# A decoder block on one core: five column pairs take a fourth seven-product step

## The diff under test

Five pairs (1, 2, 5, 10, 11) take step 5 as a fourth seven-product step, between steps 4 and 6. The forms grow from three steps to four. The sums of step 5 go to a buffer of their own; for steps 5 and 6 the weights are rounded before the sums, TensorE takes the products that need no sums first, and `t_hi` waits for the high products of the step before, no longer for all of them. Buffers move to make room; among others, the raw late forms now lie partly where `late_t_hi` of pair 3 is written, so ScalarE waits there for `late_form_lo`. A scratch area of dynamic DMA shrinks to 1024 bytes.

```diff
-FRONT_S = (((2, 4, 6),) * 3 + ((4, 6),) + ((2, 4, 6),) * 2 + ((4, 6),) * 2 + ((2, 4, 6),) * 4 + ((4, 6),) * 4)
+MORE_S = (2, 4, 5, 6)
+FRONT_S = ((2, 4, 6),) + (MORE_S,) * 2 + ((4, 6), (2, 4, 6), MORE_S) + ((4, 6),) * 2 + ((2, 4, 6),) * 2 + (MORE_S,) * 2 + ((4, 6),) * 4
...
-FORM_STEPS_X = (2, 4, 6)
+FORM_STEPS_X = (2, 4, 6, 5)
+FORM_STEPS_Y = (4, 6)
...
-        late_pick = at("late_pick", [P, 3, 2, SEQ], F32, R3)
-        late_form_raw = at("late_form_raw", [P, 3, 4, P], F32, R3 + 6144)
-        late_forms = (at("late_form_hi", [P, 3, 4, P], F32R, R3 + 18432),
-                      at("late_form_lo", [P, 3, 4, P], F32R, R3 + 24576))
+        LATE_LO = Z + 2 * AT + 12288 + 2688
+        late_pick = at("late_pick", [P, 4, 2, SEQ], F32, LATE_LO)
+        late_form_raw = at("late_form_raw", [P, 4, 4, P], F32, R3 + 4096)
+        late_forms = (at("late_form_hi", [P, 4, 4, P], F32R, R3 + 18432),
+                      at("late_form_lo", [P, 4, 4, P], F32R, LATE_LO))
...
+        more_t_raw = at("more_t_raw", [P, 3, COLS], F32, s + 2688 + 8192)
...
+        def follows_s(p, j):
+
+            return j in FRONT_S[p] and j - 1 in FRONT_S[p]
+
+        def raw_of(p, j):
+
+            return more_t_raw if follows_s(p, j) and not follows_s(p, j - 1) else t_pair[p][2]
...
                     act.wait_ge(t_step, turns * T_STEPS + T_STEPS)
+                    if follows_s(p, j):
+                        split(Chunk(FRONT_AT[p] + j))
                     if turns > 0:
-                        act.wait_ge(lo_used, front_s_before(p, j).count(1))
-                    hi, _, raw = t_pair[p]
+                        act.wait_ge(hi_used, front_s_before(p, j).count(1))
+                        act.wait_ge(t_lo_done, turns)
+                    if p == FRONT and j == FRONT_S[p][0]:
+                        act.wait_ge(x_form_lo_done, 2)
+                    hi, raw = t_pair[p][0], raw_of(p, j)
                     copy(hi[:], raw[:].rearrange("p u n -> p (u n)")).then_inc(t_hi_done, 1)
-                split(Chunk(FRONT_AT[p] + j))
+                if not follows_s(p, j):
+                    split(Chunk(FRONT_AT[p] + j))
...
                 if turns > 0:
-                    dve.wait_ge(t_lo_done, turns)
+                    dve.wait_ge(t_lo_done, turns - follows_s(p, j))
...
+                    if follows_s(p, j):
+                        split(Chunk(FRONT_AT[p] + j))
                     dve.wait_ge(t_hi_done, turns + 1)
+                    if turns > 0:
+                        dve.wait_ge(lo_used, front_s_before(p, j).count(1))
                     V.tensor_tensor(lo[:], raw[:].rearrange("p u n -> p (u n)"), hi[:].bitcast(F32),
                                     ALU.subtract).then_inc(t_lo_done, 1)
...
+                if follows_s(p, j):
+                    parts = sorted(parts, key=lambda part: part[2] >= 4)
                 begun = set()
                 for name, t, u in parts:
+                    if follows_s(p, j) and u >= 4:
+                        pe.wait_ge(t_hi_done, front_turns(p, j) + 1)
...
                 for n, (name, t, u) in enumerate(parts):
+                    if follows_s(p, j) and u >= 4:
+                        pe.wait_ge(t_lo_done, front_turns(p, j) + 1)
```

More of the change, by code:

```diff
@@ L252, in hybrid_block @@
         t_raw_x = at("t_raw_x", [P, 3, COLS], F32, R2 + AT + 8192)
[L253 to L256, removed]
+        x_pick = at("x_pick", [P, 4, 2, SEQ], F32, R2 + AT + 8192)
+        x_form_raw = at("x_form_raw", [P, 4, 4, P], F32, R2 + 6144)
+        x_form_hi = at("x_form_hi", [P, 4, 4, P], F32R, R3 + AT)
+        x_form_lo = at("x_form_lo", [P, 4, 4, P], F32R, R3 + AT + 8192)
         c_x = at("c_x", [P, 2, RT, COLS], F32, Z + VX + 8192)
@@ L325, in hybrid_block @@
         ss_y = at("ss_y", [P, RT, NB + 1], F32, s + 2592)
-        assert s + 2632 <= nc.sbuf_usable_end, (s + 2632, nc.sbuf_usable_end)
+        more_t_raw = at("more_t_raw", [P, 3, COLS], F32, s + 2688 + 8192)
+        SPARE = s + 2688
+        assert SPARE == LATE_LO
+        assert SPARE + 8192 + 6144 <= nc.sbuf_usable_end, (SPARE, nc.sbuf_usable_end)
         A_IN, WK, INT, EMC = 0, 2, 3, 4
@@ L610, in late_x_forms @@
                 steps = lambda t: t[:].bitcast(F32).rearrange("p (g k) t -> p g k t", g=4)[:, 1:4, 0:2, :]
-                nc.gpsimd.tensor_tensor(out=late_pick[:], in0=steps(xT_hi), in1=steps(xT_lo),
+                nc.gpsimd.tensor_tensor(out=late_pick[:, 0:3], in0=steps(xT_hi), in1=steps(xT_lo),
                                         op=ALU.add).then_inc(late_form_step, 1)
-                pool.wait_ge(late_form_step, 1)
+                own = slice(2 * FORM_STEPS_X[3], 2 * FORM_STEPS_X[3] + 2)
+                nc.gpsimd.tensor_tensor(out=late_pick[:, 3], in0=xT_hi[:, own, :].bitcast(F32),
+                                        in1=xT_lo[:, own, :].bitcast(F32), op=ALU.add).then_inc(late_form_step, 1)
+                pool.wait_ge(late_form_step, 2)
                 for n in range(2):
@@ L617, in late_x_forms @@
                                             op=ALU.subtract).then_inc(late_form_step, 1)
-                pool.wait_ge(late_form_step, 3)
+                pool.wait_ge(late_form_step, 4)
                 nc.gpsimd.tensor_tensor(out=late_form_raw[:, :, 2, :], in0=late_form_raw[:, :, 1, :],
                                         in1=late_pick[:, :, 0, 0:P], op=ALU.subtract).then_inc(late_form_step, 1)
-                pool.wait_ge(late_form_step, 4)
+                pool.wait_ge(late_form_step, 5)
                 nc.gpsimd.tensor_tensor(out=late_form_raw[:, :, 3, :], in0=late_form_raw[:, :, 2, :],
@@ L916, in _ @@
                         act.wait_ge(h_squared, RT * H)
-                        act.wait_ge(late_form_step, 5)
+                        act.wait_ge(late_form_step, 6)
                         copy(late_forms[0][:], late_form_raw[:]).then_inc(x_form_hi_done, 1)
@@ L1239, in front_sums @@
                     dve.wait_ge(h1_done, 2 * NB)
-                sums_of(chunk, turns, t_pair[p][2])
+                sums_of(chunk, turns, raw_of(p, j))
             def front_split(p, j):
@@ L1245, in front_split @@
                     turns = front_turns(p, j)
-                    hi, lo, raw = t_pair[p]
+                    hi, lo, raw = t_pair[p][0], t_pair[p][1], raw_of(p, j)
                     if p in (0, FRONT, GATED) and j == FRONT_S[p][0]:
                         dve.wait_ge(x_form_lo_done, {0: 1, FRONT: 2, GATED: 3}[p])
+                    if follows_s(p, j):
+                        split(Chunk(FRONT_AT[p] + j))
                     dve.wait_ge(t_hi_done, turns + 1)
+                    if turns > 0:
+                        dve.wait_ge(lo_used, front_s_before(p, j).count(1))
                     V.tensor_tensor(lo[:], raw[:].rearrange("p u n -> p (u n)"), hi[:].bitcast(F32),
                                     ALU.subtract).then_inc(t_lo_done, 1)
-                split(Chunk(FRONT_AT[p] + j))
+                if not follows_s(p, j):
+                    split(Chunk(FRONT_AT[p] + j))
             def x_forms():
@@ L1257, in x_forms @@
                 dve.wait_ge(x_lo_done, KC)
-                V.tensor_tensor(x_pick[:], steps(xT_hi).bitcast(F32), steps(xT_lo).bitcast(F32),
+                own = slice(2 * FORM_STEPS_X[3], 2 * FORM_STEPS_X[3] + 2)
+                V.tensor_tensor(x_pick[:, 0:3], steps(xT_hi).bitcast(F32), steps(xT_lo).bitcast(F32),
                                 ALU.add).then_inc(x_picked, 1)
-                dve.wait_ge(x_picked, 1)
+                V.tensor_tensor(x_pick[:, 3], xT_hi[:, own, :].bitcast(F32), xT_lo[:, own, :].bitcast(F32),
+                                ALU.add).then_inc(x_picked, 1)
+                dve.wait_ge(x_picked, 2)
                 V.tensor_tensor(x_form_raw[:, :, 0:2, :], x_pick[:, :, 0, :].rearrange("p g (a t) -> p g a t", a=2),
@@ L1958, in tile @@
                     n = ("D1", "S1", "S2", "S4").index(name)
-                    return form_pair[p][part][:, FORM_STEPS_X.index(j) - (p >= GATED), n, :]
+                    return form_pair[p][part][:, (FORM_STEPS_Y if p >= GATED else FORM_STEPS_X).index(j), n, :]
                 def moving(half, u):
@@ L1968, in front_step @@
                     pe.wait_ge(x_form_lo_done, 1 if p < FRONT else 2 if p < GATED else 3 + (p - GATED) // 2)
-                    pe.wait_ge(t_hi_done, front_turns(p, j) + 1)
+                    if not follows_s(p, j):
+                        pe.wait_ge(t_hi_done, front_turns(p, j) + 1)
+                if follows_s(p, j):
+                    parts = sorted(parts, key=lambda part: part[2] >= 4)
                 begun = set()
                 for name, t, u in parts:
+                    if follows_s(p, j) and u >= 4:
+                        pe.wait_ge(t_hi_done, front_turns(p, j) + 1)
                     begins = name not in begun and j == (s_steps[0] if name in EXTRA else 0)
@@ L2440 @@
     from concourse.bass_utils import run_bass_kernel_spmd
```

(2 more changed lines are left out.)

## The program it belongs to

```python
h = rmsnorm(x, norm_mix[l])
proj = jnp.einsum('bsd,de->bse', h, w_in[l])          # 2048 -> 18448 columns
q, k, v, o_pre, i_pre, f_pre, cb, cc, cx, ga, gb = split_columns(proj)
...
y_a = jnp.einsum('bse,ed->bsd', hm, w_branch_a[l])
y_b = jnp.einsum('bse,ed->bsd', cb * u, w_branch_b[l])
merged = jax.nn.sigmoid(ga) * y_a + jax.nn.sigmoid(gb) * y_b
```

## Baseline

| what | value |
|---|---|
| median of three runs | 1688.99 us (1688.64 to 1689.12) |
| profiled execution, its own time | 1687.64 us |
| its span in the trace | 1685.9 us |
| TensorE (PE) busy | 1673.1 us (99%), 7524 matmuls |
| VectorE (DVE) busy | 1442.3 us (86%) |
| ScalarE (ACT) busy | 917.1 us (54%) |
| granted TensorE clock | 0.998 |
| TensorE waits for other engines, all named by the waits view | 4.1 us |

### One profiled run, no edit

One profiled execution on the slowest core, in us unless ns is written; L12 is line 12 of the kernel. 1 busy time (PEld: TensorE's weight loads), 2 busy tenths in 40 slices (PEclk: granted clock), 3 DMA queues, 4 the chain that ended last, 5 costly groups with the idle time before them and its releaser, 6 DMA issues.

```text
span 1685.9 us, 19898 instructions
## 1 busy us (share of the span) xinstructions
PE 1673.1 (99%) x7524; PEld 1384.7 (82%) x7524; DVE 1442.3 (86%) x1270; ACT 917.1 (54%) x795; POOL 67.6 (4%) x66
## 2 busy tenths in 40 slices
PE   9999999999999999999999999999999999999997
PEld 7888888888888888888888888888888888888886
DVE  6988557689899998888986499999999999898987
ACT  6655444455545555555544466565656555655554
POOL 1000111300000000000000000000000000230000
PEclk9999999999999999999999999999999999999999
DMA  9465556566577555555556556566565656566653
GB/s 377 155 218 201 176 178 189 179 197 237 200 215 243 210 199 200 201 198 197 197 184 222 179 194 202 200 199 200 200 200 200 203 201 203 189 206 217 224 193 108
DMA packets 124496, 340.88 MB, mean 202 GB/s; under 512 B 7436, under 2 KB 7564, under 8 KB 123784
## 3 DMA queue, kind: packets, MB, share of 16 engines
q1 hardware_dynamic: 122592, 334.68, 58.5%
q10 hardware_dynamic: 1832, 5.22, 1.1%
HBM read 333.60 MB, written 2.10 MB: 199 GB/s over the span
## 4 chain that ended last, share of the span: by engine, by line
PE 95%; DVE 2%; issue 1%; ACT 0%; ACTq 0%; DMA 0%; POOL 0%; POOLq 0%; DVEq 0%; SPq 0%
PE ps L1974 13%; PE ps L1975 13%; PE ps L1981 13%; PE ps L2277 9%; PE ps L2279 9%; PE ps L2283 8%; PE ps L2360 4%; PE ps L2361 4%; PE ps L2365 4%; PE ps L1902 4%; PE ps L1903 4%; PE ps L1911 4%; PE ps L2002 1%; PE ps L2003 1%; PE ps L2010 1%
## 5 line engine op out<-in xcount | busy, mean ns | idle before, releaser
L658 ACT ACTIVATE w_hi<-w_raw 128x2048 fp32r<-128x2048 f32 (+1 forms) x311 | 588.4, 1897 | 336.7 <-issue 120.3
L1148 DVE TENSOR_TENSOR w_lo<-w_raw,w_hi 128x2048 fp32r<-128x2048 f32 x307 | 706.5, 2304 | 71.6 <-ACT w_hi L658 70.0
L1974 PE MATMUL ps<-w_hi,xT_hi 128*128 128x512 f32 x570 | 222.2, 390 | 0.0
L1975 PE MATMUL ps<-w_hi,xT_lo 128*128 128x512 f32 x570 | 221.9, 389 | 0.0
L658 ACT ACTIVATE t_hi<-t_raw 128x1536 fp32r<-128x1536 f32 x55 | 81.9, 1489 | 128.1 <-PE ps L2283 91.8
L1981 PE MATMUL ps<-w_lo,xT_hi 128*128 128x512 f32 x570 | 150.2, 389 | 0.0
L2277 PE MATMUL ps<-w_hi,fT_hi 128*128 128x512 f32 x356 | 140.8, 396 | 0.8 <-DVE w_lo L1148 0.8
L2279 PE MATMUL ps<-w_hi,fT_lo 128*128 128x512 f32 x356 | 138.8, 390 | 0.0
L1981 PEld LDWEIGHTS ps<-w_lo,xT_hi 128*128 128x128 f32 x570 | 106.9, 188 | 22.3 <-DVE w_lo L1148 0.2
L1974 PEld LDWEIGHTS ps<-w_hi,xT_hi 128*128 128x128 f32 x570 | 107.0, 188 | 22.1
L1975 PEld LDWEIGHTS ps<-w_hi,xT_lo 128*128 128x128 f32 x570 | 107.0, 188 | 22.1
(11 more groups left out here) (450 smaller groups left out, 3091.6 us busy)
## 6 DMA issues: line engine op xcount, KB each, us to landing
w_raw<-in_w_in SPq DMA_DIRECT2D x126, 1024.0 KB, 4.9
w_raw<-in_w_gate SPq DMA_DIRECT2D x88, 512.0 KB, 3.7
w_raw<-in_w_up SPq DMA_DIRECT2D x88, 512.0 KB, 4.6
w_raw<-in_w_down SPq DMA_DIRECT2D x44, 1024.0 KB, 5.1
w_raw<-in_w_branch_b SPq DMA_DIRECT2D x16, 1024.0 KB, 5.1
w_raw<-in_w_branch_a SPq DMA_DIRECT2D x16, 1024.0 KB, 5.2
w_raw<-in_w_out SPq DMA_DIRECT2D x16, 1024.0 KB, 5.1
late<-nat ACTq DMA_DIRECT2D x6, 448.0 KB
```

The lines of the kernel that those rows point to most:

```text
L658: copy = lambda o, i, **kw: nc.scalar.activation(o, i, ACT.Copy, **kw)
L1148: V.tensor_tensor(w_lo[:, chunk.split, :], w_raw[:, chunk.raw, :], w_hi[:, chunk.split, :].bitcast(F32), ALU.subtract).then_inc(lo_split, 1)
L1974: T.matmul(ps[:, banks[name], :], tile(0, t), moving(0, u), start=begins, stop=False)
L1975: last = T.matmul(ps[:, banks[name], :], tile(1, t), moving(0, u), start=False, stop=False)
```

## A guess before measuring

TensorE was taken to bound the kernel: 1688.99 - 3.3 for 15 fewer matmuls + 2.8 for the pair 3 wait + 0.2 for small waits gives 1688.7 us, between 1686.2 and 1690.3.

## Timing with the edit

Change in run time: +0.16%.

The changed kernel takes 1691.09 us (median of 20 runs, 1688.81 to 1692.46), the kernel before, run beside it, 1688.28 us (1687.36 to 1689.12). The ratio is 1.0016, with a 95% interval of 1.0010 to 1.0022: slower by 2.8 us, where a gain of 0.3 us was forecast.

The account below looks back on a forecast made before the run.

Parts of the forecast that it names:

- the sum: Whole kernel: 1688.99 - 3.3 for matmuls + 2.8 for the pair 3 wait + 0.2 for small waits gives 1688.7 us.
- TensorE sets the end: Five changed steps: TensorE, busy 1673.1 of 1685.9 us, loses 15 matmuls, 3.3 us, provided the other engines deliver in time.
- VectorE becomes almost full: Five changed pairs: added VectorE work of 4.35 us a pair nearly fits idle gaps; at most some tenths of a us waiting.
- In pair 3 ScalarE must wait for `late_form_lo`: Pair 3: weights of step 4 ready near 362.7, wanted by TensorE at 359.88; about 2.8 us that nothing gives back.
- The other side: Pair 3 chain runs earlier or is covered, 3.3 us kept whole: 1685.5 us; chance 0.10 for faster by over 0.2%.

## Looking back

### Why the prediction was wrong

The main cause of the slowdown is one wait in pair 3, a pair that takes no new step: it cost 3.5 us (TensorE idle for 3.4), with the half clock that followed it in the trace, 1.7 us more. With the buffers laid so that ScalarE need not wait there, and the rest of the change kept, the kernel took 1686.33 us beside 1688.04 us of before; with that wait alone put into the kernel before, it took 1691.90 us. The prediction did foresee the wait; it failed in the sum, which made the wait too short and had no term for what the clock and the moved buffers cost.

- **TensorE sets the end, and 15 matmuls are worth 3.3 us if the others deliver.** Right in kind. The five steps gave 2.99 us, four of them 0.62 to 0.68 us each, and one, in pair 1, 0.44.
- **VectorE becomes almost full, and costs some tenths of a us, mostly in pair 1.** Right for the new steps: four of the five run without a wait, and the one in pair 1 takes 5.00 us for an ideal 4.76. But 0.43 us more went in steps 0 and 1 of pair 8, which gains no step: VectorE works there without a rest, and TensorE takes up `w_lo` at 561.86 us, just after VectorE has made it (559.53 to 561.81). In the trace with `late_form_lo` alone 384 bytes further up the same steps lost nothing, with the raw late forms moved as well 0.44 us, so what makes the difference stays open.
- **In pair 3 ScalarE must wait for `late_form_lo`, and TensorE then waits about 2.8 us.** The mechanism was right, and the chain ended even sooner than forecast: TensorE went on at 362.28 us, where 362.7 was forecast. But the wait was counted from 359.88, the moment when TensorE wanted the weights before the change. The new steps of pairs 1 and 2 had by then brought TensorE forward by 1.14 us (the low products of step 3 start at 356.92 instead of 358.06), which puts that moment at 358.74, while the chain, which hangs on transfers, heads and VectorE as well, came forward by 0.4 us against the forecast. The step ahead of it was 3.54 us longer than before (8.98 for 5.44). Part of the gain was thus spent on waiting longer, and the sum counted it as kept.
- **The sum: -3.3 for the matmuls, +2.8 for the wait, +0.2 for small waits.** This is the step that failed. It priced a wait at its length, and the length at 2.8 us. After the wait the granted clock averaged 0.57 in the next 4 us, with eight matmuls 0.43 us apart instead of 0.227, and step 4 took 6.46 us for 4.75: 1.7 us that the sum had no term for. With the 0.7 us by which the wait itself was too short, that is 2.4 us. The forecast was 0.3 us faster, the two traces differ by 3.8 us the other way: 4.1 us, of which these 2.4 are the largest part and the moved buffers, next, another 1.2.
- **Moving buffers was taken as free.** It was not: `late_form_lo` in its new place slowed the seven-product steps of nine pairs by about 0.05 us each, 1.2 us in the old steps. With that buffer 384 bytes further up, all of these steps from pair 5 on took 4.76 us again.
- **The other side, the wait covered and the gain kept, at 1685.5 us.** It did not come by itself. With the raw late forms and `late_form_lo` both moved most of it came: 1685.36 us, 2.7 us below the 1688.04 of before, where this side put the gain at 3.5 us (from 1688.99).

The pieces above come from single profiled executions, and add up to 3.8 us where the medians differ by 2.8. Three traces have the wait. In two of them, with idle stretches of 3.4 and 3.1 us ahead of the matmuls, the clock fell; in the third, the kernel before with the wait alone, idle for 2.45 us, it stayed at 1.00. So the fall is not certain, and how often it happens was not traced. The spread of the spans does not settle it: runs of the changed kernel spread over 3.7 us (1687.0 to 1690.7), those with the raw late forms moved and the wait gone over 1.4 us (1684.2 to 1685.6), but those with `late_form_lo` moved as well, which have no such wait either, over 3.3 us (1682.9 to 1686.2). The Trainium skill, in the part on the clock gate of "TensorE: Matmul & The Clock Gate", says that the number of slow matmuls at a kernel's start differs from run to run of one kernel. No two runs of one kernel were traced here; the three traces with the wait, of three kernels, have eight, seven and no matmuls at 0.43 us behind it.

### What to carry to other kernels

When a change shares memory in a new way, look for the wait that this forces on engines that looked idle, also in stages that the change does not mean to touch: ScalarE was busy 54% of the span, and one added wait on it cost 3.9 us. When pricing a wait, take TensorE's arrival from the timeline as the change will have moved it, and add a term for the clock after an idle stretch: here 1.7 us behind one of 3.4 us. After moving an operand of matmuls, compare the mean duration of its matmuls between the two traces, since a few ns on each do not show as waits.

### What was unexpected of the hardware

Matmuls with `late_form_lo` as the stationary operand, which is loaded into TensorE ahead of each matmul, and those on `late_form_hi` between them, came every 0.233 us where the form started 768 bytes past a multiple of 1024, and every 0.227 us at 128 bytes past one (397 and 389 ns median duration, 188 ns for the load of the form in both). Only these two places were tried, so which distance matters, alone or against `late_form_hi`, stays open. And idle stretches of 3.4 and 3.1 us were each followed by about 3.4 us at 1.2 GHz, in one trace each, one of 2.45 us in another by none.
